# GpSimd takes part of the norm scaling at the two ple gates' entries, and the last four tiles' scaling and sum

**Profiler page.** How to read it: one execution, slowest core, us unless ns; L and a number is a source line. 1 busy time by engine, 2 the same in 40 slices (tenths; PEclk the granted TensorE clock), 3 DMA queues, 4 the chain that set the end, 5 groups by cost and what they waited for, 6 DMA issues and landing times.

```text
span 3399.5 us, 66556 instructions
## 1 busy us (share of the span) xinstructions
PE 3377.7 (99%) x29384; PEld 3355.2 (99%) x29384; DVE 2285.7 (67%) x3023; ACT 1663.9 (49%) x1789; POOL 134.9 (4%) x132
## 2 busy tenths in 40 slices
PE   9999999999999999999999999999999999999999
PEld 9999999999999999999999999999999999999998
DVE  5777679986655555555555577788646778787466
ACT  5545444455544344344444453333445677777455
POOL 0000000144400000000000000000000000000000
PEclk9999999999999999999999999999999999999999
DMA  6445455566676665655566645555554545555543
GB/s 253 159 140 186 176 214 186 187 217 210 217 237 219 216 220 206 230 189 196 198 214 221 207 173 207 190 195 186 199 199 176 200 162 199 199 181 192 204 181 137
DMA packets 125328, 669.45 MB, mean 197 GB/s; under 512 B 11056, under 2 KB 44592, under 8 KB 47344
## 3 DMA queue, kind: packets, MB, share of 16 engines
q1 hardware_dynamic: 88224, 623.44, 52.0%
q10 hardware_dynamic: 36816, 41.75, 3.7%
HBM read 643.39 MB, written 20.97 MB: 195 GB/s over the span
## 4 chain that ended last, share of the span: by engine, by line
PE 94%; DVE 3%; ACT 1%; issue 1%; DMA 0%; ACTq 0%; SPq 0%; DVEq 0%
PE PS L558 30%; PE PS L559 30%; PE PS L560 30%; PE PS L857 2%; DVE WL L1555 1%; ACT WH L1050 1%; DVE A L1579 0%; DVE WX L1555 0%; PE PS L573 0%; PE PS L748 0%; PE PS L733 0%; PE PS L839 0%; DVE OO L2100 0%; DVE XT L2106 0%; PE PS L701 0%
## 5 line engine op out<-in xcount | busy, mean ns | idle before, releaser
L1555 DVE TENSOR_TENSOR WL<-RAW,WH 128x2048 fp32r<-128x2048 f32 x576 | 1318.6, 2290 | 811.2 <-ACT WH L1050 809.0
L558 PE MATMUL PS<-A,WH 128*128 128x256 f32 x5536 | 1544.6, 279 | 7.4 <-DVE A L1579 5.1
L560 PE MATMUL PS<-A,WL 128*128 128x256 f32 x5536 | 1531.6, 277 | 0.0
L559 PE MATMUL PS<-A,WH 128*128 128x256 f32 x5536 | 1531.6, 277 | 0.0
L1050 ACT ACTIVATE WH<-RAW 128x2048 fp32r<-128x2048 f32 x576 | 1102.1, 1914 | 843.6 <-PE PS L560 830.5
L558 PEld LDWEIGHTS PS<-A,WH 128*128 128x128 f32 x5536 | 1041.8, 188 | 11.9 <-issue 4.4
L559 PEld LDWEIGHTS PS<-A,WH 128*128 128x128 f32 x5536 | 1040.3, 188 | 0.7
L560 PEld LDWEIGHTS PS<-A,WL 128*128 128x128 f32 x5536 | 1040.1, 188 | 0.0
L558 PE MATMUL PS<-CO,WH 128*128 128x256 f32 x2048 | 565.2, 276 | 0.0
L559 PE MATMUL PS<-CO,WH 128*128 128x256 f32 x2048 | 565.2, 276 | 0.0
L560 PE MATMUL PS<-CO,WL 128*128 128x256 f32 x2048 | 565.2, 276 | 0.0
(11 more groups left out here) (305 smaller groups left out, 2930.8 us busy)
## 6 DMA issues: line engine op xcount, KB each, us to landing
RAW<-in_w_in SPq DMA_DIRECT2D x175, 1024.0 KB, 4.8
RAW<-in_peer_down SPq DMA_DIRECT2D x128, 1024.0 KB, 4.8
RAW<-in_peer_up SPq DMA_DIRECT2D x128, 1024.0 KB, 5.3
RAW<-in_w_out SPq DMA_DIRECT2D x80, 1024.0 KB, 4.7
RAW<-in_w_gate SPq DMA_DIRECT2D x32, 1024.0 KB, 4.8
RAW<-in_w_query SPq DMA_DIRECT2D x16, 1024.0 KB, 4.8
gates_away<-XT ACTq DMA_DIRECT2D x16, 1024.0 KB, 8.1
RAW<-in_pool_w SPq DMA_DIRECT2D x16, 1024.0 KB, 4.8
```

What stands on the lines that cost most here:

```text
L558: e.matmul(ps, wh, x[:, k, 0, :], start=first, stop=False, skip_group_check=True)
L559: e.matmul(ps, wh, x[:, k, 1, :], start=False, stop=False, skip_group_check=True)
L560: return e.matmul(ps, wl, x[:, k, 0, :], start=False, stop=last, skip_group_check=True)
L1555: e.tensor_tensor(W_LOW[c], RAW[:, c % NRAW, :], W_HIGH[c].bitcast(F32), ALU.subtract).then_inc(s_lo, 1)
```

**Timings so far.**

| what | before |
|---|---|
| median of 3 runs | 3400.58 us |
| lowest and highest run | 3400.43 and 3405.73 us |
| span of the profiled execution | 3399.5 us |
| TensorE busy | 3377.7 us (99%) |
| VectorE busy | 2285.7 us (67%) |
| ScalarE busy | 1663.9 us (49%) |
| GpSimd busy | 134.9 us (4%) |

**Reference program.**

```python
o = jnp.einsum('bse,ed->bsd', y, w_out[i])
x = x + rmsnorm(o, g_post[i])
gate = jax.nn.sigmoid(jnp.einsum('bsd,de->bse', rmsnorm(x, g_ple_in[i]), w_ple_gate[i]))
e = jnp.einsum('bsk,kd->bsd', p[i], w_ple[i])
x = x + rmsnorm(e * gate, g_ple_out[i])
```

**Modification.** In `dve_ple`, VectorE multiplies only pieces 0 and 1 of `OO` by `R`. GpSimd multiplies pieces 2 to 5 (twelve of sixteen tiles), in both layers, when `R` is there; VectorE waits for its semaphore `s_op` before it adds such a piece to x. At the end, VectorE scales and adds tiles 8 to 11 as before and stops; GpSimd scales tiles 12-13 and 14-15 of e and then adds them to x, and SyncE's last two transfers wait for GpSimd's semaphore `s_lx`. The table of waits before `R` is written anew names GpSimd's products.

```diff
     r_last = {1: (s_ev, EV[C_WO - 1]), 2: (s_ev, EV[C_D1 + 55]), 3: (s_ev, EV[C_L[0] + 77]),
-              4: (s_om, 6), 5: (s_ev, EV[C_G[0] + 15]), 6: (s_em, 6), 7: (s_ev, EV[C_L[1] + 70]),
-              8: (s_om, 12), 9: (s_ev, EV[C_G[1] + 15])}
+              4: (s_op, 4), 5: (s_ev, EV[C_G[0] + 15]), 6: (s_em, 6), 7: (s_ev, EV[C_L[1] + 70]),
+              8: (s_op, 8), 9: (s_ev, EV[C_G[1] + 15])}
...
         for x in (1, 2):
             k0, k1 = PIECES["last"][x]
-            e.wait_ge(s_upd, UPD["last", 1] + x + 1)
+            e.wait_ge(s_lx, x)
             e.dma_start(o4[:, k0:k1, :], XT[:, k0:k1, :]).then_inc(s_out, 16)
...
         def to_x(x):
             k0, k1 = PIECES["gate"][x]
-            e.wait_ge(s_om, 6 * l + x + 1)
+            if x < 2:
+                e.wait_ge(s_om, 2 * l + x + 1)
+            else:
+                e.wait_ge(s_op, 4 * l + x - 1)
             e.tensor_tensor(XT[:, k0:k1, :], XT[:, k0:k1, :], OO[:, k0:k1, :], ALU.add).then_inc(s_upd, 1)
...
         for x in range(6):
-            times_r(x)
+            if x < 2:
+                times_r(x)
...
         if l:
-            for x, (k0, k1) in enumerate(LAST_SCALE + PIECES["last"]):
+            for x, (k0, k1) in enumerate(LAST_SCALE + PIECES["last"][:1]):
...
+        pool_entries(e)
+
+    def o_times_r(e, l):
+
+        e.wait_ge(s_r, 2 * (3 + 4 * l) + 2)
+        for k0, k1 in PIECES["gate"][2:]:
+            e.tensor_tensor(OO[:, k0:k1, :], OO[:, k0:k1, :], R[:, :].unsqueeze(1).broadcast_to([128, k1 - k0, T]),
+                            ALU.mult).then_inc(s_op, 1)
+
+    def last_by_pool(e):
+
+        e.wait_ge(s_r, 20)
+        for k0, k1 in PIECES["last"][1:]:
+            e.wait_ge(s_eg, 16 + k1)
+            e.tensor_tensor(EE[:, k0:k1, :], EE[:, k0:k1, :], R[:, :].unsqueeze(1).broadcast_to([128, k1 - k0, T]),
+                            ALU.mult).then_inc(s_lt, 1)
+        for x in (1, 2):
+            k0, k1 = PIECES["last"][x]
+            e.wait_ge(s_lt, x)
+            e.tensor_tensor(XT[:, k0:k1, :], XT[:, k0:k1, :], EE[:, k0:k1, :], ALU.add).then_inc(s_lx, 1)
+
+    def pool_entries(e):
+        o_times_r(e, 0)
+        o_times_r(e, 1)
+        last_by_pool(e)
```

More of the change, by code:

```diff
@@ L308, in build @@
     s_out = sem("out_landed")
+    s_lt, s_lx = sem("last_scaled_by_pool"), sem("last_x_by_pool")
     s_hi = sem("chunk_high_made")
@@ L324, in build @@
     s_fin, s_fx = sem("pair_added_in_psum"), sem("pair_evacuated")
+    s_op = sem("o_scaled_by_pool")
     s_om, s_eg, s_em = sem("o_scaled"), sem("e_times_gain"), sem("e_scaled")
```

**Predicted.** TensorE, busy 99% of the span, was taken as the bound, losing time only in waits for VectorE and after its last matmul. Two entries at 3.35 plus the end at 3.4 gave +10.1 us on 3400.58, 3410.7; range 3399 to 3420.

**Outcome.** About level: a run takes 0.46% more time than it did.

The change made the kernel slower: 3416.62 us median (3414.74 to 3420.86) against 3401.04 of before in the same comparison, a ratio of 1.0046 with a 95% interval of 1.0034 to 1.0059. The change run once more, beside more runs of before, gave 3414.81 against 3403.06, 1.0035 (1.0021 to 1.0048). The two say 12 to 16 us; the forecast was +10.1, in a range of 3399 to 3420.

What follows compares the result with a forecast made beforehand.

Steps and rivals of the forecast that it cites:

- forecast's own 3405 to 3413: Whole kernel: the band around the forecast time of 3410.7 us, given a 45% chance.
- rival 3: GpSimd's holds on VectorE last to each operation's recorded end: S 9.2 us, +14.5 in all, 3415.1; 8%.
- rival 4: TensorE's entry waits make the granted clock fall to 0.51, twice: +16.9 us in all, 3417.5; 13%.
- An entry: Each gate entry: chunk C_G+2 comes later, second wait goes, piece 4 starts +3.35 us later, or S - 3.85.
- the end: Behind the last R: GpSimd's product holds VectorE's sum, GpSimd's last sum ends at 3400.15 against 3396.73, +3.4 us.
- S: Time GpSimd's four products hold VectorE in an entry: 7.2 us, from 0.30 per 128 columns; bounds 3.8 and 14.4.
- rival 2: Low hold: part of the 0.30 us is a start paid once; 1.4 to 4.5 us slower, 3402.0 to 3405; 17%.
- The holes, 1.8 us: VectorE's idle gaps in an entry (0.12, 0.58, about 0.5, 0.58) let GpSimd in and absorb 1.8 us of holds.
- What is late next: Behind VectorE's new waits in an entry: low halves and chunks for TensorE; C_G+5's load moves 4.2 us, hidden.
- The parts of the wait: TensorE's waits in an entry come in several parts of 1 to 2.5 us, about 5 us together, matmuls between.
- rival 1: GpSimd's products don't hold VectorE, S near 0: entry waits go, -3.05 us, end -0.25, 3397.3; 8%.
- the two waits: TensorE in each entry waits for chunk C_G+2 and piece 4's low halves: 0.72 + 0.85 us first entry, about 1.5 second.

Runs made afterwards that it cites:

- e7: e1 with GpSimd multiplying its pieces by constant 1.0 (tensor_scalar, one operand) in place of R; 3400.56 us, ratio 0.9999 to before.
- e6: The change, with GpSimd starting only when the low half of chunk C_G+1 is made, some 8 us behind R; 3413.96 us, ratio 1.0037 to before.
- e4: The change, with ScalarE's evacuation of the first four e banks moved ahead of piece 1's high halves; 3414.84 us, ratio 1.0032 to before.
- e5: The change, with TensorE repeating the last two e products twice (24 matmuls) where it waits for its PSUM bank; 3415.67 us, ratio 1.0044 to before.
- e10: The change run once more unaltered, with more rounds, against the kernel before; 3414.81 us, ratio 1.0035.
- e3: e1 with GpSimd writing zeros (memset) in place of its products, so no SBUF reads; 3399.80 us, ratio 0.9989 to before.
- e1: The change at both entries only, the end restored to VectorE as before; 3411.35 us, ratio 1.0022 to before.
- e2: The kernel before with only the end changed to GpSimd's scaling and adding; 3407.78 us, ratio 1.0009 to before.
- e8: The kernel before, no GpSimd, with VectorE's product of piece 2 moved earlier and piece 5's later; 3401.25 us, ratio 1.0001 to before.

**Why the prediction was right, and where it wasn't.**

The direction, the place and the mechanism were right: GpSimd's reads hold VectorE, and that makes C_G+2 late. The time lay in the range. The forecast's own 3405 to 3413 is +4.4 to +12.4 on the median of before; the first comparison, +15.6, lies above it, where rivals 3 and 4 had put their times, and the second, +11.7, inside it. An entry with its gate costs 4.4 to 4.7 us, where 3.35 was predicted, and the end 3.5, where 3.4 was. Behind these sums stand steps that were wrong, and in part they met in the middle.

- **The size of the holds, S.** Predicted 7.2 us an entry, measured 6.3. The slope was taken from an operation with one operand of 128 columns (0.30 us in the earlier trace rows) and carried to two operands. By e7 one operand holds 0.83 us for 1024 columns, so 128 would hold 0.1; where the other 0.2 of the 0.30 came from isn't shown. Two operands hold 1.1 us for 512 columns and 2.1 for 1024, in proportion, and the second operand made up for the wrong slope. The number was near for the wrong reason; rival 2 rightly doubted the slope, but its low price left out the second operand.
- **The holes, 1.8 us, absorb next to nothing.** This is the step that failed. The prediction let GpSimd in at VectorE's waits for ScalarE and at the gap in front of the first sum. It took a turn behind every operation instead, so all four holds fell into the first nine microseconds, where VectorE had work, and the holes behind stayed empty. Only the 0.12 in front of the first sum may have taken something (0.98 there, 1.09 at the next). With 0 for the holes the prediction's sum is 6.3 - 1.2 - 0.85 = 4.25; 4.4 to 4.7 was measured. Where a turn does fall into a hole, the hole absorbs: in e6 two longer products hold the low halves behind a hole of 0.58 by 3.52 us, where in the change they hold theirs by 4.25.
- **What is late next.** The bank wait of 3.06 us was missed: the text named what stands behind VectorE's waits, but not that ScalarE's evacuation of e stands behind the high halves of piece 1, which wait for VectorE. e4 shows that it cost nothing in the end, since the chunk C_G+2 was later still.
- **The parts of the wait.** Predicted several parts of 1 to 2.5 us, some 5 in all; measured 3.1, 1.0 and 0.3, 4.4 in all. The clock fell behind the first, which the prediction had named as a sign of being wrong (rival 4). e5 and e10 show that this cost nothing in the first entry and some 0.3 us in the second, because TensorE had to wait for VectorE in that stretch whatever its clock.
- **The end.** +3.4 predicted, +3.5 measured, by luck. GpSimd wasn't kept out until VectorE's first sum; it took turns with the products, which went from 3.56 to 6.78 us. The last sum is VectorE's of tiles 8 to 11, not GpSimd's, and it ends 1.5 us later, not 3.4. The other 2.0 us are the transfers that SyncE's order keeps behind that sum, which the prediction left out.
- **No hold (rival 1)** is what e3 shows without reads: 1.6 us less an entry, where 1.5 was worked out from the two waits.
- **The whole recorded time (rival 3).** The Trainium skill (SBUF — State Buffer, Who interferes with whom) has the two engines exclude each other for a whole instruction. That they exclude each other, e1 and e3 show. The hold is the reading, though: 0.29 to 0.83 us of e7's operations, whose four take 10.41. In the change S is 6.3 us, not the 9.2 of rival 3, whose time was near all the same.

Beyond the 3.9 + 4.1 + 3.5 = 11.5 us of its stretches by R, the first profile of the change has 2.2 us more in layer 0's gate behind the entry. Some 0.6 of them, which e10 has too, are the delay of TensorE that R to R leaves out. The other 1.7, which e2 has with the entries of before, belong to TensorE's pace.

**What to carry to other kernels.**

In this kernel work moved from VectorE to an idle GpSimd would have been free only if the two hadn't read from SBUF at the same time. Here 3.5 us of products taken from VectorE came back as 6.3 us of holds; price such a move by the holds that it puts on VectorE's two-operand work, and let no idle time of VectorE pay for them unless the trace shows that the turns fall there. When a wait is taken away (e4, e5, e8), follow the chain to what is late next before counting it as a gain. And when the engine that finishes a piece changes, look at the order in which the transfers behind it are started: here three that were ready stood behind one that wasn't.

**What the runs showed of the hardware.**

TensorE's matmuls have two paces at the same granted clock of 1.0. In layer 0's gate, before and after (line groups in a stretch: duration in ns, min/median/max, first and last start):

```profile
L558 PE MATMUL PS<-A,WH x122: 276/276/276, 2658.8 to 2700.0; 128*128 128x256 f32 x122
```

```profile
L560 PE MATMUL PS<-A,WH x136: 281/281/281, 2659.0 to 2706.7; 128*128 128x256 f32 x136
```

Each row is one of three matmuls of a block: (2700.0 - 2658.8) / 121 / 3 = 113.5 ns, and (2706.7 - 2659.0) / 135 / 3 = 117.8 ns for a matmul. In the entries and gates of these profiles the pace changes only where TensorE waits or where a few products of another form stand between (line 604; line 573, after the change 575), and a stretch keeps the one that it got. In e10's first gate, matmuls start 0.118 us apart in front of the four products of line 575 at 2658.90 and 0.113 behind them, with no wait there. Of the ten profiles beside before and after, the gate stretch of layer 0 took 66.6 to 69.0 us, with kernels that have the change and kernels that haven't at both ends (e8 66.6, e1 66.9, e3 and e4 69.0), and the change itself took 68.9 and 67.3. By the starts of all matmuls, in blocks of 24, the profile of e2 has 984 more of them at 117.8 ns than that of before; at 4.3 ns each that is 4.2 of the 4.9 us by which it is longer outside its end (3407.85 - 3399.48 - 3.5). That it makes the scatter of a few us between runs is likely and not shown, and what decides the pace wasn't tried.
